# Turns of the identity in three waits of TensorE ahead of a norm, and in one ahead of a layer's second gates

### What is the reference?

```python
def trunk(x, cond, ...):
    cond_act = jax.nn.silu(cond)
    for i in range(DEPTH):                                   # DEPTH = 4
        mod = (cond_act @ ada_w[i] + ada_b[i])[:, None, :]   # ada_w[i]: 1024 x 6144
        sh1, sc1, g1, sh2, sc2, g2 = [mod[..., n * D:(n + 1) * D] for n in range(6)]
        h = rms_norm(x, norm1_g[i]) * (1 + sc1) + sh1
        m = pool_mix / na_latent or na_context / fourier_mix   # i % 3 = 0, 1, 2
        x = x + g1 * m
        h = rms_norm(x, norm2_g[i]) * (1 + sc2) + sh2
        x = x + g2 * moe(h, router_w, router_b, w_gate[i], w_up[i], w_down[i])
    return rms_norm(x, final_norm_g)
```

### What was edited?

A function `keep_busy(n)` turns the identity n times into PSUM bank 2; nothing reads the result. It is called with 14 at the end of layers 0, 1 and 2, behind the last `combine` and `fill`, and with 30 in layer 3 between `ada(11, 4, ...)` and the second gates. No semaphore, load or other instruction is changed.

```diff
@@ -1255,6 +1255,11 @@
                 t, ends = FILLS[l]
                 ada(t, ends[part], ends[part + 1], l, base)
 
+            def keep_busy(n):
+
+                for i in range(n):
+                    pe.transpose(ps[:, 2, (i % 4) * P:(i % 4 + 1) * P], ident, ident)
+
             def ada_turn(t):
                 pe.wait_ge(s_rows, t + 1)
                 for m in range(4):
@@ -1647,6 +1652,7 @@
                         pool_tokens(l)
                         first_gates(l, 1)
                         ada(11, 4, ADA_UNITS, l, base)
+                        keep_busy(30)
                         second_gates(l, 0)
                         second_gates(l, 1)
                         ada_turn(11)
@@ -1795,6 +1801,7 @@
                 combine(GROUP - 1, pe.snap(base * 8), 1)
                 if l + 1 < DEPTH:
                     fill(l + 1, 1, base)
+                    keep_busy(14)
```

### What did one profiled run look like?

How to read it: one execution, slowest core, us unless ns; L and a number is a source line. 1 busy time by engine, 2 the same in 40 slices (tenths; PEclk the granted TensorE clock), 3 DMA queues, 4 the chain that set the end, 5 groups by cost and what they waited for, 6 DMA issues and landing times.

```text
span 1374.9 us, 18765 instructions
## 1 busy us (share of the span) xinstructions
PE 1288.9 (94%) x6817; PEld 607.3 (44%) x6817; DVE 382.8 (28%) x809; ACT 329.0 (24%) x674; POOL 38.8 (3%) x76
## 2 busy tenths in 40 slices
PE   3879999999899999999999899999999889999996
PEld 1434434343748444443443454444444344434342
DVE  1241222222233215222222314122231443222324
ACT  1231222122223113221221313122221341212122
POOL 3010000000000001000000000000000000000000
PEclk9889999999999999999999999999999989999998
DMA  9999999999997997999999979799999997999995
GB/s 373 420 418 420 421 422 421 421 423 421 318 384 284 358 392 304 378 422 420 422 421 422 416 279 372 286 423 422 422 422 421 416 396 265 422 421 422 422 422 238
DMA packets 87257, 535.19 MB, mean 389 GB/s; under 512 B 11192, under 2 KB 13336, under 8 KB 25760
## 3 DMA queue, kind: packets, MB, share of 16 engines
q1 hardware_dynamic: 82336, 527.47, 94.1%
q0 software_dynamic: 3120, 5.23, 1.1%
q10 hardware_dynamic: 1744, 1.73, 0.4%
HBM read 532.26 MB, written 2.12 MB: 389 GB/s over the span
## 4 chain that ended last, share of the span: by engine, by line
PE 79%; DMA 11%; DVE 6%; issue 2%; ACT 2%; SPq 0%; DVEq 0%; ACTq 0%
PE ps L1693 28%; PE ps L1742 13%; DMA ring<-in_moe_w_up_dram 9%; PE ps L1678 5%; PE ps L1249 4%; PE ps L1383 4%; PE ps L1347 4%; PE ps L1754 4%; PE ps L1392 2%; PE ps L1716 2%; DMA ring<-in_ada_w_dram 2%; PE ps L1727 2%; PE ps L1709 1%; PE ps L1319 1%; PE ps L1552 1%
## 5 line engine op out<-in xcount | busy, mean ns | idle before, releaser
L1693 PE MATMUL ps<-ring,xg 128*64 128x512 f32 x1024 | 466.9, 599 | 7.5 <-DMA ring<-in_moe_w_up_dram 7.4
L1695 PE MATMUL ps<-ring,xg 128*64 128x512 f32 x1024 | 467.1, 599 | 0.0
L1693 PEld LDWEIGHTS ps<-ring,xg 128*64 128x64 f32 x1024 | 132.4, 137 | 264.4 <-issue 256.2
L1742 PE MATMUL ps<-ring,act 128*64 128x512 f32 x1024 | 231.6, 594 | 6.2 <-DVE act L1178 6.0
L1187 DVE SCALAR_TENSOR_TENSOR gb<-ps,gslot,g2x 128x512 f32<-128x512 f32 x128 | 90.2, 747 | 356.2 <-PE ps L1742 356.2
L1742 PEld LDWEIGHTS ps<-ring,act 128*64 128x64 f32 x1024 | 76.0, 137 | 146.2 <-issue 131.5
L1695 PEld LDWEIGHTS ps<-ring,xg 128*64 128x64 f32 x1024 | 132.6, 137 | 0.0
L747 ACT ACTIVATE y_hi<-gb 128x512 fp32r<-128x512 f32 x128 | 77.2, 627 | 196.2 <-DVE gb L1187 117.9
L1249 PE MATMUL ps<-ring,cact 128*32 128x512 f32 x768 | 92.6, 618 | 8.8 <-ACT cact L543 5.0
L734 ACT ACTIVATE gu<-ps 128x512 f32<-128x512 f32 x64 | 38.2, 597 | 225.2 <-PE ps L1695 225.2
L1196 DVE TENSOR_TENSOR y_lo<-gb,y_hi 128x512 fp32r<-128x512 f32 x128 | 84.6, 691 | 17.6 <-ACT y_hi L747 16.4
(11 more groups left out here) (191 smaller groups left out, 1078.4 us busy)
## 6 DMA issues: line engine op xcount, KB each, us to landing
ring<-in_moe_w_gate_dram SPq DMA_DIRECT2D x128, 1024.0 KB, 16.8
ring<-in_moe_w_up_dram SPq DMA_DIRECT2D x128, 1024.0 KB, 18.4
ring<-in_moe_w_down_dram SPq DMA_DIRECT2D x128, 1024.0 KB, 18.0
ring<-in_ada_w_dram SPq DMA_DIRECT2D x96, 1024.0 KB, 17.8
ring<-in_attn_wqkv_dram SPq DMA_DIRECT2D x12, 1024.0 KB, 18.3
ring<-in_attn_wo_dram SPq DMA_DIRECT2D x4, 1024.0 KB, 19.1
ring<-in_fourier_w_dram SPq DMA_DIRECT2D x4, 1024.0 KB, 22.9
ring<-in_pool_w_dram SPq DMA_DIRECT2D x2, 1024.0 KB, 25.7
```

Source lines behind the costliest of these rows:

```text
L1693: mg = pe.matmul(ps[0:SLOTS, B_GU, :], xg[:, b, e, :], wg[:, i * F:(i + 1) * F], start=(b == 0), stop=(b == DB - 1))
L1695: mu = pe.matmul(ps[SLOTS:P, B_GU, :], xg[:, b, e, :], wu[:, i * F:(i + 1) * F], start=(b == 0), stop=(b == DB - 1))
L1742: mm = pe.matmul(ps[r * SLOTS:(r + 1) * SLOTS, B_Y, :], act[:, j, :], w[:, i * D + r * HALF:i * D + (r + 1) * HALF], start=(j == 0), stop= ...
```

### How fast was the old version?

| what | before |
| --- | --- |
| time, median of 3 runs | 1374.45 us |
| the profiled execution, span | 1374.9 us |
| TensorE busy | 1288.9 us (94%) |
| VectorE, ScalarE busy | 382.8 us, 329.0 us |
| DMA, mean over the span | 389 GB/s; 421 or so where it never pauses |
| TensorE's share of the chain of waits, and DMA's | 79%, 11% |
| layer 1: first turn of the norm to first product of the mixer | 347.88 to 352.37 us |
| layer 3: the same | 1092.76 to 1097.70 us |
| DMA's busy share, 1118 to 1122, 1132 to 1136, 1140 to 1144 us | 1.02, 0.14, 0.01 |
| ScalarE's first `hT` of layer 3's second norm | starts at 1124.32 us |
| layer 3's router takes `hT` | 1127.46 us |

### Did it help?

About level: a run takes 0.25% less time than it did.

| what | before | after |
| --- | --- | --- |
| time, median of 19 executions of each | 1373.13 us | 1370.32 us |
| ratio, 95% interval | | 0.9975 (0.9967 to 0.9983) |
| the profiled execution, span | 1374.9 us | 1370.1 us |
| its mean granted clock | 0.976 | 0.982 |
| TensorE busy | 1288.9 us | 1289.9 us |

The kernel became faster by 0.25%, which is 3.4 us (2.3 to 4.5). The two medians differ by 2.8 us; the ratio goes by the means, 1369.6 and 1373.1 us, and leaves out one execution of before (3748 us) and two of after (1922 and 2222 us, the clock granted at 0.65 and 0.56 in the mean) that were slow as a whole. The median of before differs from the one in front because more executions of it were timed beside the changed kernel.

A forecast was written before the change was run, and what follows sets the result against it. TensorE's order of work was taken to set the end around each place; 1.6 us in layer 2, 0.45 us at layer 3's first norm and some 3.0 us at its second gates, together 5.0 us, gave 1369.6 us (1366.8 to 1372.6).

The forecast's parts named there:

- the turns cost nothing: In the filled waits: 14 turns take 1.6 us of 2.40 and 2.45 us, 30 take 3.3 to 3.6 of 4.09 us.
- The rival that they would run at half clock and overrun: In the filled waits: each turn takes 0.22 us, overrunning by 2.5 and 0.7 us, ending near 1379 us; chance of slower 0.04.
- Layer 2's products, 1.6 us to come back: Layer 2's products on xh: about 3.2 us ran at half clock, and 1.6 us of that comes back.
- Layer 3's second gates, 3.0 us won up to hT: Gates go from 3.78 to 1.9 us, the 20 turns behind them halve, and hT starts some 3.0 us earlier.
- Layer 3's first norm, 0.45 us: From layer 3's first norm turn to its mixer: 4.94 us against layer 1's 4.49, so 0.45 us is won.
- Layer 1, nothing: Layer 1's norm gains nothing, since its turns already ran at full clock behind the same 2.40 us wait.
- Together 5.0 us: Sum of the gains expected in layer 2's products, layer 3's first norm and layer 3's second gates: 5.0 us.
- all of it kept: Time won on TensorE should be kept, since DMA, though near its full rate, pauses later in the layer with the ring full.
- The unfilled wait: The 2.03 us wait ahead of layer 3's router: its clock fall may stay or move, worth about 1 us either way.

### Why was the prediction right, and where its sum was too large?

**The main cause.** The kernel became faster by 3.4 us because TensorE's clock no longer falls to 1.2 GHz behind four of its waits, which turns of the identity now fill to within some 0.7 us: those of 2.40 to 2.45 us at the starts of layers 1, 2 and 3, and the one of 4.09 us ahead of layer 3's second gates. The numbers that show it: behind the wait ahead of the gates the granted clock was 0.50 before and 1.00 after, and the way from the gates to the router took 9.21 us and 8.66 us in two traces of before, and 6.35 us in both of after. Behind layer 2's wait the granted clock was 0.58 before and 1.00 after, and the products on xh up to the next `ada` took 9.70 and 9.88 us in before, 8.18 and 8.19 in after. With the 30 turns alone only the gates sped up, with the 14 turns alone only layer 2's products did; the 30 alone brought 1.6 us (0.3 to 3.0) of time, and the 14 alone a change inside its uncertainty (ratio 0.9995, 0.9982 to 1.0008). The places are shown by the traces; what each is worth in the timed executions is known only this roughly.

**That it is the idle time, and not the presence of instructions.** This was shown by fewer turns. With 5 and 10 in place of 14 and 30, the waits had 1.7 and 2.85 us of idle time left, the clock fell again behind layer 2's wait and the gates, and the time could not be told from before's (ratio 0.9994, 0.9982 to 1.0006). Eight traces were taken: two of before, two of after, and one each with the 30 turns alone, the 14 turns alone, 5 and 10 turns, and 28 and 60 turns. Over all of them the falls count as follows:

| idle time left in the wait | falls behind it |
| --- | --- |
| 4.09 us, gates | 3 of 3 |
| 2.85 us, gates | 1 of 1 |
| 2.45 us, layer 2 | 3 of 3 |
| 1.76 us, layer 2 | 1 of 1 |
| 2.40 us, layers 1 and 3 | 3 of 6 |
| 1.70 us, layers 1 and 3 | 0 of 2 |
| under 0.8 us, layers 1 to 3 | 0 of 12 |
| under 0.7 us, gates | 0 of 4 |

The place counts beside the length: layer 2's wait had its fall in each trace that left 1.76 us or more, and the nearly equal waits of layers 1 and 3 only in some. Why they differ is open. And 5 and 10 turns were not without effect: the mean granted clock of their executions was 0.984, against 0.982 in before and 0.986 in after.

**That the turns cost nothing.** Right. The prediction held a turn for 0.12 us at full clock and found room for all; 14 took 1.75 us and 30 took 3.49 us, each with 0.7 us to spare. The rival that they would run at half clock and overrun did not come true. With 28 and 60 turns they did overrun the waits, and the kernel was 4.3 us slower than after. The prediction also had the clock full during these waits; in before it fell 0.9 us ahead of the end of the wait at the gates, which changes nothing in its sum.

**Layer 2's products, 1.6 us to come back.** Right: 1.5 to 1.7 us by the traces.

**Layer 3's second gates, 3.0 us won up to hT.** About right in the traces: 2.67 us between the first trace of before and that of after, and 2.3 to 3.4 us from the gates to the router. Both parts that were named are seen, the gates themselves (3.78 to 1.98 us) and the 20 turns behind them (3.5 to 2.4 us). What reached the first expert product differs: 3.3 us between the first traces (21.7 to 18.4 us from the gates on), 2.0 us between the second (21.5 to 19.5), where after's clock fell late in the router.

**Layer 3's first norm, 0.45 us.** Wrong size: 0.10 us. It was taken from layer 1's 4.49 us, but layer 3's mixer can't start before hT is written: its first product waited 0.16 us for hT in before and 0.87 us in after, so quicker turns mostly lengthen that wait. Every trace without a fall there had 4.84 or 4.85 us, and 4.79 with 28 turns.

**Layer 1, nothing.** The prediction gave it nothing, since its turns ran at full clock. That is right for the trace that it was read from, and not for the kernel. In the second trace of before, and with the 30 turns alone, the same 2.40 us wait had a fall behind it that cost 0.46 us. The prediction took the falls of one execution for those of every one.

**The step that failed: "Together 5.0 us", all of it kept.** In its place 3.4 us (2.3 to 4.5) were measured, and 3.3 us when the whole change was timed again, so the forecast gain was half as large again as the measured one. That the predicted 1369.6 us stood so near the measured 1370.3 was in part luck: the sum was too large, and it was taken from a time 1.3 us higher than before's later median. What the runs show of the missing part:

- The execution of before that the prediction was read from was a long one, 1374.9 us of span against a mean of 1371.2 over 35 others, at a mean clock of 0.976 against 0.982. It had two falls, at 540 and 858 us in the routers of layers 1 and 2, each worth 1.6 to 1.7 us, which no filled wait touches. Each trace of after has one such fall too, so they are not removed. That before's first trace had two of them and after's one made their spans differ by 4.8 us and look like the forecast; no run shows that the change had a part in it. These falls explain the spans; they were no term of the sum.
- Some of what is won is lost among the experts, whose last group waits for DMA. In layers 1 and 2 the experts took 0.45 and 0.73 us longer in the first trace of after than in the first of before, with 1.2 us of waits for `moe_w_up` in each against 0.6. In layer 3 they took 1.07 us longer in the second trace of after than in the second of before. TensorE's waits from 1130 us on in that trace of after (total us, times, longest), and the two of them for DMA:

```profile
PE ps L1748 <- DVE act L1178: 1.6, 4, 0.4
PE ps L1760 <- DVE y_lo L1196: 1.5, 1, 1.5
PE ps L1699 <- DMA ring<-in_moe_w_up_dram: 1.1, 2, 0.7
...
1338.63 0.61 PE L1699 MATMUL ps<-ring,xg 128*64 128x512 f32 x1 [0.35 <-DMA ring<-in_moe_w_up_dram]
1343.60 0.61 PE L1699 MATMUL ps<-ring,xg 128*64 128x512 f32 x1 [0.73 <-DMA ring<-in_moe_w_up_dram]
```

The second trace of before has no wait for DMA in that stretch. The prediction held that all would be kept, since DMA pauses with the ring full. It is only partly so: the pause lies around the start of a layer's experts (84 GB/s from 1130 to 1140 us in that trace of after), then DMA runs at 422 GB/s from 1160 to 1350 us, and TensorE still has to wait for it near their end. Over the three layers the experts took 696.8 and 696.5 us in the traces of before, and 698.0 and 697.3 in those of after, so 0.5 to 1.5 us went there. No run tests this loss by itself, and it isn't there in every trace (with the 30 turns alone layer 3's experts took 235.05 us against 234.97 and 234.77), so its mean size stays open. So does whether router falls are likelier once the waits are filled; with two of eight traces in either of the two routers that can't be told.

**The unfilled wait.** The prediction said that the fall behind the 2.03 us ahead of layer 3's router may stay or move. It stayed in the first trace of after, from 1124.0 us, 1.0 us behind the end of the wait. In the second there was none behind this wait; the clock fell 8.8 us later, from 1129.0 us, behind a wait of 1.36 us in the same router. With 28 and 60 turns neither came. From the router to the experts it took 12.03, 13.18 and 11.58 us in these three, so a fall cost 0.5 to 1.6 us there, around the 1 us that was named.

The page "TensorE: Matmul & The Clock Gate" of the Trainium skill, in its section "What's actually happening", has a monitor that sets TensorE's clock by how busy the engine was of late, at one of two levels, and says that the place of a change shifts from run to run. The traces agree: 0.50 or 1.00 and nothing between in a steady stretch, and falls behind the same 2.40 us wait of layers 1 and 3 in 3 of 6 cases.

### What carries over to other kernels?

Where the granted clock falls behind a wait of TensorE, products into a PSUM bank that nothing reads at the time can hold it, if they fill the wait nearly (0.7 us was left here) and don't overrun it; too few (5 and 10 in place of 14 and 30) left the falls behind layer 2's wait and the gates', too many (28 and 60) cost 4.3 us of the gain. Read the price from the stretch behind the wait, and take off what waits for another engine there at full clock too (0.45 us was in truth 0.10). Before summing, look at a second execution and at its mean clock: which falls stand in a trace is in part chance, and one trace can hold two more than another. Then ask what comes to limit the stretches behind the one that is quickened: here TensorE came to wait for DMA at the end of the experts.

### What was not expected of the hardware?

Waits of 2.40 us were enough for the clock to fall, and the same wait did so in some executions and not in others. In the routers of layers 1 and 2 it fell some 1.4 to 2.7 us behind a wait of only 0.81 to 0.83 us (the wait before that, of 1.59 or 1.72 us, had ended 6 us before that one ended), with products by 16 columns between: four products of x then took 2.5 to 3.7 us in place of 1.98. This happened in two of eight traces in layer 1 and in two of eight in layer 2, so that the short wait alone doesn't decide it.

The falls are also not all of one length. Those behind the waits at the layers' starts lasted 3 to 4 us, those at the gates 6.8 to 13.7 us in the four traces that have them. In the one of the second trace of before TensorE was busy for 11.95 of 13.5 us and the clock stayed at 0.50. Each of the eight traces also has a fall or two in layer 0's experts, beside a wait of 2.05 to 2.36 us for DMA, which the change doesn't touch.
